# Attention units inside the even mixer's input panels, and a first feed-forward begun in pieces

## The edit

The start of the kernel: the first weight panel comes in two halves, x in five pieces over two queues, the gains over a third; the squares of x are all ScalarE's and their sum VectorE's. The first two accumulators are copied out unscaled, and `rinv` is multiplied in afterwards, so the statistics come behind panel 1. The even mixer's attention is cut into 8 units of one block and four heads. Units 0 to 4 are scored in the middle of input panels 9 to 13, between the fourth and the fifth of their 8 input tiles, and turned and multiplied by v around the panels that follow. The rest is dealt out among the gate products. GpSimd loads its tables one per panel, and the bias in four pieces.

```diff
@@ start, SyncE's queue
-            for t, name in ((gains, "gains"), (eps, "eps")):
-                sp.dma_start(t[:], d[name]).then_inc(gains_landed, 16)
-            for c in range(DT // X_PIECE):
-                if c % 2 == 0:
-                    load_panel(c // 2, c // 2, DT * P, d["gu1"][0, 0, c // 2], first=True)
-                piece = slice(c * X_PIECE, (c + 1) * X_PIECE)
-                sp.dma_start(x[:, piece, :], d["xT"][:, piece, :]).then_inc(x_landed[c], 16)
+            sp.dma_start(raw[0][:, 0:FIRST], d["gu1"][0, 0, 0][:, 0:FIRST]).then_inc(first_landed, 16)
+            sp.dma_start(raw[0][:, FIRST:DT * P], d["gu1"][0, 0, 0][:, FIRST:DT * P]).then_inc(raw_landed[0], 16)
+            x_piece(sp, 2)
+            load_panel(1, 1, DT * P, d["gu1"][0, 0, 1], first=True)
+            x_piece(sp, 4)
@@ start, TensorE
-                        panel(n0, n0 % 2, hx_hi, hx_lo, range(DT), split_input)
-                        if f == 0:
-                            pe.wait_ge(consts_landed, CONSTS)
-                        stats(sumsq_steps(norm), others=1 if f == 0 else 0)
-                        panel(n0 + 1, (n0 + 1) % 2, hx_hi, hx_lo, range(DT))
-                        if f == 0:
+                        panel(n0, n0 % 2, hx_hi, hx_lo, range(DT), split_input, first=(f == 0))
+                        if f:
+                            stats(sumsq_steps(norm))
+                        panel(n0 + 1, (n0 + 1) % 2, hx_hi, hx_lo, range(DT))
+                        if f == 0:
+                            pe.wait_ge(consts_landed, CONSTS)
+                            stats(0)
                             by_distance()
@@ start, ScalarE
+            def first_tile():
+                square(0)
+                square(1)
+                act.wait_ge(panel_done, 1)
+                act.activation(halves(gate[:]), acc_of(0), ACT.Copy).then_inc(acc_read, 1)
+                split_hi(2, 0, DT * P)
+                for t in range(2, DT):
+                    square(t)
+                split_hi(3, 1, DT * P)
+                root(stat(0), D)
+                act.activation(halves(up[:]), acc_of(1), ACT.Copy).then_inc(acc_read, 1)
...
@@ even mixer, TensorE
-                    panel(n, n % 2, hx_hi, hx_lo, range(DT), split_input if t == 0 else None)
+                    if t < FIRST_SWA:
+                        panel(n, n % 2, hx_hi, hx_lo, range(DT), split_input if t == 0 else None)
+                    else:
+                        panel(n, n % 2, hx_hi, hx_lo, range(DT // 2), end=False)
+                        if t == FIRST_SWA + 1:
+                            turn_v()
+                        if t >= FIRST_SWA + 2:
+                            swa_values(t - FIRST_SWA - 2)
+                        swa_score(t - FIRST_SWA)
+                        panel(n, n % 2, hx_hi, hx_lo, range(DT // 2, DT), begin=False)
+                        if t >= FIRST_SWA + 1:
+                            swa_turn(t - FIRST_SWA - 1)
...
-                for g in range(SGT):
-                    gate_matmul(g)
-                    if g == 0:
-                        swa_score(0)
-                turn_v()
-                for n in range(BLOCKS):
-                    if n + 1 < BLOCKS:
-                        swa_score(n + 1)
-                    else:
-                        swa_sample_score()
-                    swa_values(n)
-                swa_sample_values()
+                gate_matmul(0)
+                turn_v_new()
+                swa_values(3)
+                swa_score(5)
+                gate_matmul(1)
+                swa_turn(4)
+                swa_values(4)
+                swa_score(6)
+                gate_matmul(2)
+                swa_turn(5)
+                swa_values(5)
+                swa_score(7)
+                gate_matmul(3)
+                swa_turn(6)
+                swa_values(6)
+                swa_sample_score()
+                swa_turn(7)
+                mixer_out_begin(EVEN_OUT, SGU_TILES, even_piece("gate", 3) + 1, (0,))
+                swa_values(7)
+                swa_sample_turn()
+                mixer_out_begin(EVEN_OUT, SGU_TILES, even_piece("gate", 3) + 1, (1,))
+                swa_sample_values()
                 mixer_out(EVEN_OUT, SGU_TILES, SWA_TILES, EVEN_PIECES)
@@ scores of a unit: the two kv heads' row halves alternate
-                for h in range(HEADS):
-                    if n and h % GROUP == 0:
-                        pe.wait_ge(swa_biased, 2 * (n - 1) + h // GROUP + 1)
-                    r = HD * (h // GROUP)
+                for i in (0, 2, 1, 3):
+                    r = HD * (i // 2)
```

More of the change, by code:

```diff
@@ L189, in decoder_step @@
         put = region(region_h, end_h)
-        prob = [put(f"prob{s}", [P, HEADS, 2 * WIN]) for s in range(2)]
-        prob_t = put("prob_t", [P, 2, HEADS, WIN])
-        v_tok = put("v_tok", [P, BLOCKS, P])
+        PROB = [P, GROUP, 2 * WIN]
+        prob = [at(f"prob{s}", PROB, F32, t.manual_sbuf_range[0]) for s, t in enumerate((gate, rms))]
+        PROB_T = [P, 2, GROUP, WIN]
+        prob_t = [at(f"prob_t{s}", PROB_T, F32, mix_lo.manual_sbuf_range[0] + GROUP * size([P, T]) + s * size(PROB_T))
+                  for s in range(2)] + [put(f"prob_t{s}", PROB_T) for s in (2, 3)]
         v_new = put("v_new", [DS, DB, P])
@@ L291, in decoder_step @@
         gains_landed = sem("gains_landed")
-        x_landed = [sem(f"x_landed{s}") for s in range(DT // X_PIECE)]
-        late_squared = sem("late_squared")
+        eps_set = sem("eps_set")
+        first_landed = sem("first_landed")
+        first_hi = sem("first_hi")
+        first_lo = sem("first_lo")
+        first_scaled = sem("first_scaled")
+        x_landed = [sem(f"x_landed{s}") for s in range(len(X_PIECES))]
+        squared = sem("squared")
         others_added = sem("others_added")
@@ L406, in swa_halves, with halves_before, prob_t_of @@
             return (1,) if n == 0 else (0, 1)
-        def swa_units(n):
-            return sum(2 * len(swa_halves(b)) for b in range(n))
+        def halves_before(u):
+            return sum(len(swa_halves(v // 2)) for v in range(u))
+        def prob_t_of(u):
+            return prob_t[u % 2 if u < GROUP else 2 + u % 2]
         FFNS = ((START["f0"], 0, 0), (START["f1"], 1, 2), (START["f2"], 2, 3), (START["f3"], 3, 5))
@@ L507, in load_vals, with x_piece, wait_x @@
                    .then_inc(vals_landed[home], 16)
-        late_square = (up, prod, gate, silu, rms)
+        x_square = [at(f"x_square{t}", [P, T], F32, region_hid + t * size([P, T])) for t in range(DT)]
+        FIRST = DT // 2 * P
+        def x_piece(eng, c):
+            a, b = X_PIECES[c]
+            eng.dma_start(x[:, a:b, :], d["xT"][:, a:b, :]).then_inc(x_landed[c], 16)
+        def wait_x(eng, t):
+            for c, (a, b) in enumerate(X_PIECES):
+                if t == a:
+                    eng.wait_ge(x_landed[c], 16)
         block = ctx.enter_context(nc.Block())
@@ L637, in ffn, with mixer_out_begin @@
                             panel(n1 + 2 * i + s, (n1 + s) % 2, hid_hi, hid_lo, range(FT))
-            def mixer_out_begin(start, tiles, pieces):
+            def mixer_out_begin(start, tiles, pieces, which=(0, 1)):
                 pe.wait_ge(mix_done, pieces)
-                for t in range(2):
+                for t in which:
                     panel(start + t, (start + t) % 2, mix_hi, mix_lo, tiles, end=False)
@@ L687, in turn_v, with turn_v_new @@
             def turn_v():
+                pe.wait_ge(acc_read, S_EVEN + V_TILE + 1)
+                for n in range(BLOCKS):
+                    last = pe.transpose(ps[:, 6, n * P:(n + 1) * P], pre[:, V_TILE, n * P:(n + 1) * P], ident[:])
+                last.then_inc(v_turned, 1)
+            def turn_v_new():
                 pe.wait_ge(acc_read, EVEN_OUT)
-                pe.wait_ge(mix_ready, SGU_PIECE + SGT)
-                for n in range(BLOCKS):
-                    pe.transpose(ps[:, 4, n * P:(n + 1) * P], pre[:, V_TILE, n * P:(n + 1) * P], ident[:])
@@ L713, in swa_values @@
[L713 to L736, removed]
@@ new lines, in swa_score @@
+            def swa_score(u):
+                n, pair = u // 2, u % 2
+                if u == 0:
+                    pe.wait_ge(acc_read, S_EVEN + K_TILE + 1)
+                    pe.wait_ge(v_ln_read, 5)
+                else:
+                    pe.wait_ge(swa_biased, u)
+                if u >= 2:
+                    pe.wait_ge(swa_copied, halves_before(u - 1))
+                k0 = swa_halves(n)[0]
+                for i in (0, 2, 1, 3):
+                    r = HD * (i // 2)
+                    at0 = 4 * 512 + i * 2 * WIN
+                    last = pe.matmul(ps_flat[:, at0 + k0 * WIN:at0 + 2 * WIN],
+                                     pre[r:r + HD, Q_TILE + 2 * pair + i % 2, n * WIN:(n + 1) * WIN],
+                                     pre[r:r + HD, K_TILE, (n - 1 + k0) * WIN:(n + 1) * WIN], start=True, stop=True)
```

(226 more changed lines are left out.)

245 lines of the change are left out of this document (121 added, 124 removed).

## The program it belongs to

```python
def swiglu(x, w_gate, w_up, w_down):
    return (jax.nn.silu(x @ w_gate) * (x @ w_up)) @ w_down

def even_mixer(h, buf_k, buf_v, w_in, w_out, sinks, rel_bias, ln_g, ln_b, w_s, b_s):
    p = h @ w_in
    q, k, v, u, g = jnp.split(p, [A_Q_W, A_Q_W + A_KV_W, A_Q_W + 2 * A_KV_W,
                                  A_Q_W + 2 * A_KV_W + SG_WIDTH], axis=-1)
    ...
        a, nk, nv = swa_prompt(q, k, v, sinks, rel_bias)     # window 128, 8 heads, 2 kv heads
    ...
    sg, v_rows = spatial_gate(u, g, ln_g, ln_b, w_s, b_s)    # gelu, LayerNorm, 128x128 mixing
    return jnp.concatenate([a, sg], axis=-1) @ w_out, nk, nv, v_rows
```

## Where the time went without the edit

| | |
|---|---|
| time, median of 3 runs | 2225.06 us |
| the profiled execution's own time | 2226.62 us |
| its span | 2225.0 us |
| TensorE matmul busy | 2150.4 us (97%) |
| VectorE busy | 1033.4 us (46%) |
| ScalarE busy | 707.4 us (32%) |
| 0 to 32 us: TensorE, VectorE, ScalarE, GpSimd busy | 18.17, 20.13, 17.86, 10.26 us |
| first weight panel on the chain of waits: DMA of 4.09 us, landed at | 5.95 us |
| 511 to 595 us: TensorE, VectorE, ScalarE busy | 74.31, 43.50, 35.29 us |
| 511 to 595 us: granted TensorE clock, share of full speed | 0.72 |

### One profiled run, no edit

The page is one execution under the profiler, slowest core; times in us unless marked ns, Lnnn a source line. Parts: engine busy times, 40 slices in busy tenths (PEclk is TensorE's granted clock), DMA queues, the critical chain, the costliest instruction groups (busy, mean ns, idle before and its releaser), DMA issues.

```text
span 2225.0 us, 41360 instructions
## 1 busy us (share of the span) xinstructions
PE 2150.4 (97%) x16632; PEld 2058.0 (92%) x16632; DVE 1033.4 (46%) x1301; ACT 707.4 (32%) x910; POOL 275.2 (12%) x285
## 2 busy tenths in 40 slices
PE   7999999999899999999999999999888899999997
PEld 7999999997799999999999999999834599999997
DVE  5442444555564423445443344566735364423444
ACT  5431222323435412223441222222225244412221
POOL 1001001300140000013000000403035330000003
PEclk9999999996899999999999999999989899999998
DMA  3235223220032222222222222232379522222221
GB/s 129 85 101 132 84 86 101 89 104 33 20 107 85 97 83 85 85 97 82 86 92 88 81 89 94 90 111 84 114 207 270 156 77 94 95 84 81 89 97 66
DMA packets 68853, 218.62 MB, mean 98 GB/s; under 512 B 10669, under 2 KB 23021, under 8 KB 68688
## 3 DMA queue, kind: packets, MB, share of 16 engines
q1 hardware_dynamic: 59440, 192.70, 26.3%
q0 software_dynamic: 9328, 24.75, 4.2%
HBM read 212.65 MB, written 5.78 MB: 98 GB/s over the span
## 4 chain that ended last, share of the span: by engine, by line
PE 89%; DVE 4%; DMA 2%; ACT 2%; SPq 2%; issue 1%; DVEq 0%; ACTq 0%
PE ps L592 83%; DMA raw<-down 1%; PE ps L917 1%; DVE rinv L1326 1%; SPq L483 1%; DVE w_lo L1316 1%; DMA keys<-pool_kt 1%; SPq L466 1%; ACT prob L1126 1%; PE ps L944 1%; PE ps L849 0%; PE ps L681 0%; PE ps L680 0%; PE ps L707 0%; ACT w_hi L1059 0%
## 5 line engine op out<-in xcount | busy, mean ns | idle before, releaser
L592 PE MATMUL ps<-hx_hi,w_hi 128*128 128x272 f32 x3376 | 703.1, 290 | 17.0 <-DVE hx_lo L1337 13.8
L1059 ACT ACTIVATE w_hi<-raw 128x1024 fp32r<-128x1024 f32 (+2 forms) x299 | 335.9, 1124 | 1188.1 <-PE ps L592 1155.7
L592 PE MATMUL ps<-hx_hi,w_lo 128*128 128x272 f32 x3376 | 700.2, 289 | 0.0
L592 PE MATMUL ps<-hx_lo,w_hi 128*128 128x272 f32 x3376 | 697.5, 288 | 0.0
L592 PEld LDWEIGHTS ps<-hx_hi,w_hi 128*128 128x128 f32 x3376 | 532.1, 189 | 20.8 <-issue 14.3
L592 PEld LDWEIGHTS ps<-hx_lo,w_hi 128*128 128x128 f32 x3376 | 532.0, 189 | 0.0
L592 PEld LDWEIGHTS ps<-hx_hi,w_lo 128*128 128x128 f32 x3376 | 528.2, 189 | 0.0
L1316 DVE TENSOR_TENSOR w_lo<-raw,w_hi 128x1024 fp32r<-128x1024 f32 (+2 forms) x299 | 423.2, 1415 | 125.1 <-ACT w_hi L1059 124.8
L592 PE MATMUL ps<-hid_hi,w_hi 128*128 128x272 f32 x1408 | 291.8, 288 | 4.2 <-DVE w_lo L1316 4.2
L592 PE MATMUL ps<-hid_lo,w_hi 128*128 128x272 f32 x1408 | 291.5, 288 | 0.0
L592 PE MATMUL ps<-hid_hi,w_lo 128*128 128x272 f32 x1408 | 291.4, 288 | 0.0
(11 more groups left out here) (282 smaller groups left out, 1566.0 us busy)
## 6 DMA issues: line engine op xcount, KB each, us to landing
raw<-gu SPq DMA_DIRECT2D x176, 512.0 KB, 3.2
raw<-down SPq DMA_DIRECT2D x64, 704.0 KB, 4.1
keys<-pool_kt SPq DMA_DIRECT2D x128, 144.0 KB, 3.9
vals<-pool_v POOLq DMA_DIRECT2D x128, 128.0 KB, 3.9
raw<-odd_in SPq DMA_DIRECT2D x21, 512.0 KB, 3.2
raw<-even_in SPq DMA_DIRECT2D x14, 512.0 KB, 3.2
raw<-even_out SPq DMA_DIRECT2D x8, 512.0 KB, 3.2
raw<-odd_out SPq DMA_DIRECT2D x8, 512.0 KB, 4.2
```

The source lines that it names most:

```text
L592: last = pe.matmul(acc[slot][0:m, a, 0:TH], w, r[:, t, a * TH:(a + 1) * TH], start=(begin and t == tiles[0] and one == 0), stop=((end if s ...
L1059: act.activation(w_hi[slot][:, 0:cols], raw[slot][:, 0:cols], ACT.Copy).then_inc(w_hi_done, 1)
```

## Timing with the edit

The edit saved 0.95% of the run time.

The changed kernel took 2204.14 us, the median of 4 runs (2202.08 to 2207.9), against 2225.09 us before; the ratio is 0.9905 with a 95% interval of 0.9885 to 0.9925, so about 21 us less (17 to 26). The profiled execution took 2202.08 us with a span of 2200.4 us.

The account below looks back on a forecast made before the run. TensorE was taken to bound the kernel, with time lost where it isn't running panels: 2225 less 8 us at the start and 13 in the even mixer gives about 2204 us, range 2192 to 2216.

Parts of the forecast that it names:

- 8 us for the start: Start of the kernel: the steady stream of panels begins near 23 to 24 us instead of 32.21, about 8 us gained.
- 13 for the even mixer: Even mixer: net gain 78 - 12 - 57, about 9 us, to 25 if the clock holds; likeliest 13.
- when the stream of panels begins: Start: panel 0 ends near 15 us, panel 1 near 21, steady stream from 23 to 24.
- the squares to be out of the way: Start: the new order moves the squares aside, since the reciprocal root is needed only after panel 1.
- About 12 us: Input panels: four to five attention units moved in add about 12 us at full clock and hide their softmax.
- the feared way to a slower time: Input panels: VectorE stalls four or five by 5 us each, tail at half clock, about 2232 us; slower chance 0.04.
- 55 to 60 us: Behind the input panels: remaining gates, scores, value products and sample, about 40 us at full clock, put at 55 to 60.
- to 25 if the clock holds: Even mixer: upper end of the net gain, from about 9 us to 25, likeliest 13.
- What the prediction had as a doubt: Behind the input panels: the gates themselves seem to bring the clock down, so 55 to 60 us instead of about 40.

## Review

### Why the prediction was right, and which step missed

**The main cause of the measured outcome.** Of the 21 us, the new start alone gave 8.0 and the even mixer alone 12.7. In the even mixer the change puts five of the eight attention units between the halves of input panels, where TensorE has panel work while VectorE and ScalarE make the softmax, and where its clock stays full. Before, all of the attention stood behind the panels. There 29.3 us of the chain were softmax on VectorE and ScalarE (547.90 to 577.19), and the gate products ran mostly at half clock. From the second input panel to the late output panels the time fell from 158.92 to 139.32 us in the two traces, of which the gate products, on the chain in both, are 8.6 (24.6 us before and 16.0 after).

That the place is the cause was shown by moving the five units back behind the panels, with the rest unchanged: this brought the kernel from 0.9905 of the time before to 1.0046, about 31 us. The moved units cost 10.5 us in the panels and 37.07 behind them; TensorE waited for 18.8 us of these and was busy for 18.2, at a mean clock of 0.57. Putting 160 matmuls that nobody needs into these waits held the clock at 1.00 and gave back about 9 us, in spite of some 20 us more work. So both shares are real, the hidden softmax and the clock. How large each is in the measured 21 us stays open. What comes behind the units took 53.36 us at 0.83 in the changed kernel and 64.64 at 0.66 with the units moved back, but with the old start and the units in the panels it took 62.20 at 0.67, so this difference is not shown to come from the place.

**The clock.** In the kernel before, the granted clock was 0.50 from 516 to 548 us and 1.00 from 552 to 564. The same code behind the panels took 54.23 us at a mean of 0.84 in an execution of the changed kernel, and 63.08 at 0.68 in one of the kernel with the old start. The Trainium skill, in TensorE: Matmul & The Clock Gate, "What's actually happening", says that the clock has two levels, set by how busy the engine has been of late, and that the number of slow matmuls differs from run to run. The traces agree on the two levels and on the difference between executions. But in the kernel before the clock was at 0.55 on average from 511 to 540 us although TensorE's records are busy for 28.03 of 29.00 us; a busy record did not go with a full clock there. With the five units moved behind the panels TensorE was busy for 18.23 of 37.07 us at a clock of 0.57, and with the waits filled the clock was 1.00. The Trainium skill, in TensorE: Matmul & The Clock Gate, "Loop structure matters more than you think", says that a long wait for a DMA before each matmul brings the clock down to half. The waits here were for a softmax, and the clock fell with them as well.

**The sum, and the luck in it.** Forecast were 8 us for the start and 13 for the even mixer, 2204 us. Run alone, the new start measured 8.0 us (4.9 to 11.1) and the mixer with the table loads 12.7 (7.8 to 17.8); the whole measured 2204.14. The even mixer's mechanism was right, but so close a sum is partly luck: the steady stream of panels began 4.5 us earlier and not 8, and the mixer's two profiles gave 10.7 and 19.6 us.

**The step that missed: when the stream of panels begins.** The prediction put the end of panel 0 near 15 us, of panel 1 near 21, and the stream at 23 to 24, from VectorE's eight lower halves of x at 0.70 us each and its weight splits, some 8 us. Panel 0 ended at 18.34, panel 1 near 24.4 and the stream began at 27.74, 4.5 us before the old 32.21 and not 8. The sum counted VectorE's work and neither its waits for the loads nor ScalarE: 412 GB/s at a DMA share of 1.04 went through from 5 to 10 us, the tiles of x that the splits wait for landed at 10.26 us, and the upper halves and weight splits of both engines then took until 17.27. It also took the squares to be out of the way, but six of the seven sums of squares were made after panel 0, until 25.71 us, and TensorE waited 1.5 us for them. That the start alone still measured 8.0 us is not explained by its own rows, which show 4.6; the interval reaches down to 4.9.

**The even mixer, term by term.** "About 12 us" for the units in the panels was 10.5. No panel stalled: TensorE was idle 0.52 of 85.09 us there, so the feared way to a slower time, VectorE overrun inside the panels, did not come. "55 to 60 us" for what stays behind counts without the 6 us of output panels begun early; it was 48.2 in the changed kernel's profile (54.23 - 6.01) and 55.8 in that of the mixer run alone (63.08 less 7.3, one of the two begun panels being slow). The estimate of 9 us "to 25 if the clock holds" had the right thing in it: the profile of the mixer alone gave 10.7 us, at a clock of 0.68 behind the panels, and that of the changed kernel 19.6, at 0.84. What the prediction had as a doubt, the clock behind the panels, makes the 8.9 us between them.

**What did not matter.** Scoring the heads in their own order, without alternating row halves, left the time at 0.9908. Putting the four gates nearly in a row gave 0.9925, some 4 us more, with intervals that overlap.

### What to carry to other kernels

Where a stretch of small products follows a stream of dense panels, read the granted clock and the chain beside the busy time: a busy engine at half clock looks bound by work, and it may stand beside the chain and not on it. Small products placed between halves of a dense panel ran here at full clock and hid their own waits (10.5 us instead of 37.07). Where they can't be placed there, dense matmuls that nobody needs, put into their waits, can pay: here they gave back about 9 us of 31. At a start bound by loads, count the bytes that must land before the last tile, not only the engines that split it.

### What the runs showed of the hardware

- TensorE's clock fell about 3 us after the end of the panels in the kernel before, while the gate products ran without a wait (pairs of 0.41 us from 510.94, 0.60 at 513.85, 0.72 from 518.47), and about 20 us after it in the changed kernel's profile (about 535 against 515.7).
- The same code behind the panels took 54.23 us in the profile of the changed kernel and 63.08 in that of the kernel with the old start; TensorE's idle time was 5.2 and 4.9 us and its clock 0.84 and 0.68, so the 9 us are the clock's. A single profile is not the kernel's time. The whole gain read from two profiles was 24.6 us of span, the median gain 21.
- Eight score instructions of 64 rows took 2.00 to 2.02 us at half clock, with the row halves alternating or in twos; with four heads of one half and then four of the other, as before, 16 took 5.60 us. That it is the grouping was not tried apart.
